# Narrow parameter loads on GpSimd's queue, Newton's steps between modulation units, row sums one per task

### What does this kernel compute?

```python
mod = jax.nn.silu(c) @ w_mod[l] + b_mod[l]
sh1, sc1, g1, sh2, sc2, g2 = jnp.split(mod[:, None, :], 6, axis=-1)
h = rms_norm(x, norm_mix_g[l]) * (1.0 + sc1) + sh1
x = x + g1 * hybrid_mixer(h, ...)      # w_in projection, three attention branches, gates, w_out
h = rms_norm(x, norm_ffn_g[l]) * (1.0 + sc2) + sh2
f = swiglu(h, ...) if l % 2 == 0 else moe_swiglu(h, ...)   # dense, then top-2 of 8 experts
x = x + g2 * f
# after both layers: rms_norm(x, final_norm_g)
```

### What was edited?

- Newton's iteration works on both token tiles at once in three instructions a step, and in the first norm three modulation units stand one before each of its three steps.
- The 13 narrow loads and three of the four gain loads move behind the first norm's column sums on GpSimd's queue; the 13 were on ScalarE's queue.
- The narrow parameters are split at the third unit of the first value group and the lambda exponentials taken at its last unit; before, ScalarE did both at the last and VectorE both at the third.
- Row sums of the modulation (`mod_sum`) follow `scores` of a later task, one a task, and not in tasks 9 to 11; at the end one after each last `gate` or `lift` unit. Quotas of the second layer change.
- A last value or gate unit that begins a task's fill stands ahead of `weigh`; `forget`, `forget_turn` and `cumsum` stand first in their fills.

```diff
-          (1, 1, 1, 1, 1, 1, 2, 2, 2, 2, 2, 2, 2, 2, 2, 2, 2, 1, 1, 2))
+          (1, 1, 1, 1, 1, 2, 2, 2, 2, 2, 2, 2, 2, 2, 2, 2, 2, 2, 1, 0))
...
-    fills[9] = fills[9][:2] + [("forget", None, {})] + fills[9][2:]
+    fills[9] = [("forget", None, {})] + fills[9]
...
         ops += [("scores", None, dict(t=t))]
+        if f[0][0] in ("v", "gate") and f[0][2]["last"]:
+            ops += f[:1]
+            f = f[1:]
+            cut -= 1
         ops += [("weigh", None, dict(t=t))]
...
-    last = places[19][9]
+    last = places[19][4]
+    sums = []
...
         if o[0] == "scores":
-            while done < len(todo) and todo[done][0] == "mod_sum":
-                woven.append(todo[done])
-                done += 1
+            if sums and o[2]["t"] not in (9, 10, 11) and o[2]["t"] > sums[0][0]:
+                woven.append(sums.pop(0)[1])
+            t = o[2]["t"]
         for _ in range(after.get(i, 0)):
...
             woven.append(todo[done])
             done += 1
-        if i == last:
-            woven += todo[done:]
-            done = len(todo)
+            while done < len(todo) and todo[done][0] == "mod_sum":
+                sums.append((t, todo[done]))
+                done += 1
+        if i >= last and sums and o[0] in ("gate", "lift") and o[2]["last"]:
+            woven.append(sums.pop(0)[1])
...
# GpSimd
-                for n, g_ in enumerate((norm_mix_g[0], norm_ffn_g[0], norm_mix_g[1], norm_ffn_g[1])):
+                pool.dma_start(gcol[:, 0, :], norm_mix_g[0].rearrange("(kb p) -> p kb", p=P)).then_inc(gcol_landed, 16)
+            pool.wait_ge(col_sums, 2)
+            with nc.allow_non_contiguous_dma(reason="a few small parameters"):
+                for dst, src in loads:
+                    pool.dma_start(dst, src).then_inc(consts_landed, 16)
+            mod_begin(1, 0, 2)
+                for n, g_ in ((1, norm_ffn_g[0]), (2, norm_mix_g[1]), (3, norm_ffn_g[1])):
                     pool.dma_start(gcol[:, n, :], g_.rearrange("(kb p) -> p kb", p=P)).then_inc(gcol_landed, 16)
...
# ScalarE
-                for dst, src in loads:
-                    act.dma_start(dst, src).then_inc(consts_landed, 16)
...
# ScalarE (and VectorE alike, with lambdas())
+                    if l == 0 and kind == "v" and a["dst"] == 0:
+                        if a["k0"] == 4:
+                            small_parameters()
+                        elif a["last"]:
+                            small_exponentials()
...
# VectorE
-                for _ in range(3):
-                    both([TS(t[:, i:i + 1], y[:, i:i + 1], y[:, i:i + 1], h[:, i:i + 1], ALU.mult, ALU.mult) for i in range(NT)])
-                    both([TS(y[:, i:i + 1], t[:, i:i + 1], 1.5, y[:, i:i + 1], ALU.subtract, ALU.mult) for i in range(NT)])
+                for k in range(3):
+                    if k < len(between):
+                        use(between[k])
+                    step(TT(t, y, y, ALU.mult))
+                    step(TT(t, t, h, ALU.mult))
+                    step(STT(y, t, 1.5, y, ALU.subtract, ALU.mult))
...
-                dve.wait_ge(gcol_landed, 16 * 2 * DEPTH)
+                dve.wait_ge(gcol_landed, 16 * 2 * DEPTH if n else 16)
...
-            norm_factors(0)
-            for u in units[6:12]:
+            norm_factors(0, units[6:9])
+            for u in units[9:12]:
```

More of the change, by code:

```diff
@@ L159, in mixer_ops @@
         fills[t], fills[t + 1] = f[:len(f) // 2], f[len(f) // 2:]
-    fills[9] = fills[9][:2] + [("forget", None, {})] + fills[9][2:]
-    fills[10] = fills[10][:2] + [("forget_turn", None, {})] + fills[10][2:]
-    fills[11] = fills[11][:2] + [("cumsum", None, {})] + fills[11][2:]
+    fills[9] = [("forget", None, {})] + fills[9]
+    fills[10] = [("forget_turn", None, {})] + fills[10]
+    fills[11] = [("cumsum", None, {})] + fills[11]
     ops = qk(0) + va
@@ L197, in mixer_ops @@
         t = o[2]["t"] if o[0] == "scores" else t
-        if t >= 0 and o[0] in ("qk", "v", "gate", "lift", "values"):
+        if t >= 0 and o[0] in ("qk", "v", "gate", "lift", "values") and ops[i + 1][0] != "weigh":
             places.setdefault(t, []).append(i)
@@ L210, in mixer_ops @@
         if o[0] == "scores":
-            while done < len(todo) and todo[done][0] == "mod_sum":
-                woven.append(todo[done])
-                done += 1
+            if sums and o[2]["t"] not in (9, 10, 11) and o[2]["t"] > sums[0][0]:
+                woven.append(sums.pop(0)[1])
+            t = o[2]["t"]
         for _ in range(after.get(i, 0)):
-            while todo[done][0] == "mod_sum":
-                woven.append(todo[done])
-                done += 1
             woven.append(todo[done])
             done += 1
-        if i == last:
-            woven += todo[done:]
-            done = len(todo)
-    assert done == len(todo)
+            while done < len(todo) and todo[done][0] == "mod_sum":
[3 more added lines that the diff above has]
+            woven.append(sums.pop(0)[1])
+    assert done == len(todo) and not sums
     if l + 1 == DEPTH:
@@ L843, in _ @@
             g = nc.gpsimd
+            loads = [
+                (subg[:, 0, :], subln_g[0].partition_broadcast(P)),
+                (subg[:, 1, :], subln_g[1].partition_broadcast(P)),
+                (bf[:, 0, :], b_forget[0].partition_broadcast(P)),
+                (bf[:, 1, :], b_forget[1].partition_broadcast(P)),
+                (wf[:, 0], w_in[0, :, FC:GC].rearrange("(kb p) n -> p kb n", p=P)),
+            ]
+            loads += [(lamv[:, l, k, :], v[l].partition_broadcast(P))
+                      for l in range(DEPTH) for k, v in enumerate((lam_q1, lam_k1, lam_q2, lam_k2))]
             g.memset(rel[:], 0.0).then_inc(rel_cleared, 1)
@@ L868, in _ @@
             with nc.allow_non_contiguous_dma(reason="gains as columns"):
-                for n, g_ in enumerate((norm_mix_g[0], norm_ffn_g[0], norm_mix_g[1], norm_ffn_g[1])):
+                pool.dma_start(gcol[:, 0, :], norm_mix_g[0].rearrange("(kb p) -> p kb", p=P)).then_inc(gcol_landed, 16)
[4 more added lines that the diff above has]
+            mod_begin(1, 0, 2)
+            with nc.allow_non_contiguous_dma(reason="gains as columns, two narrow matrices"):
+                for n, g_ in ((1, norm_ffn_g[0]), (2, norm_mix_g[1]), (3, norm_ffn_g[1])):
                     pool.dma_start(gcol[:, n, :], g_.rearrange("(kb p) -> p kb", p=P)).then_inc(gcol_landed, 16)
-            pool.wait_ge(col_sums, 2)
-            mod_begin(1, 0, 2)
-            with nc.allow_non_contiguous_dma(reason="two narrow matrices"):
                 pool.dma_start(wf[:, 1], w_in[1, :, FC:GC].rearrange("(kb p) n -> p kb n", p=P))\
@@ L982, in _ @@
             bias_loads = [(rel[:, 0:N_BIAS], rel_bias), (buck[:], buckets), (block_sb[:], blocked)]
[L983 to L991, removed]
             with nc.allow_non_contiguous_dma(reason="one small vector"):
@@ L1005, in _ @@
                     squares(i, half)
-            with nc.allow_non_contiguous_dma(reason="a few small parameters"):
-                for dst, src in loads:
-                    act.dma_start(dst, src).then_inc(consts_landed, 16)
             act.wait_ge(bias_rows, 16)
@@ L1032, in small_parameters, with small_exponentials @@
                 A(ident_r[:], ident[:], copy).then_inc(ident_r_made, 1)
+            def small_exponentials():
                 act.wait_ge(lam_sum, 4)
@@ L1055, in mixer @@
                                 .then_inc(bank_read[i], 1)
-                        if l == 0 and a["dst"] == 0:
-                            small_parameters()
                     elif kind == "gate" and a["last"]:
@@ L1837, in step, with norm_factors @@
                 dve.wait_ge(dve_step, count[0])
-            def norm_factors(n):
+            def norm_factors(n, between=()):
                 y, h, t = [stat[:, c:c + NT] for c in (RS, SQ, TMP)]
@@ L1844, in norm_factors @@
                 step(STT(h, h, 0.5 * EPS, stat[:, SQ + NT:SQ + 2 * NT], ALU.add, ALU.add))
-                newton(y, h, t)
+                newton(y, h, t, between)
                 if n == 3:
@@ L1853, in norm_factors, with newton @@
                     TS(diag[:, i, :], ident[:], stat[:, RS + i:RS + i + 1], None, ALU.mult).then_inc(diag_made, 1)
-            def newton(y, h, t):
+            def newton(y, h, t, between=()):
                 step(TS(y.bitcast(I32), h.bitcast(I32), -0.5, float(0x5F3759DF - (1 << 22)) - 2.0 ** 31, ALU.mult, ALU.add))
-                for _ in range(3):
-                    both([TS(t[:, i:i + 1], y[:, i:i + 1], y[:, i:i + 1], h[:, i:i + 1], ALU.mult, ALU.mult) for i in range(NT)])
-                    both([TS(y[:, i:i + 1], t[:, i:i + 1], 1.5, y[:, i:i + 1], ALU.subtract, ALU.mult) for i in range(NT)])
[L1863 to L1868, removed]
+                for k in range(3):
[4 more added lines that the diff above has]
+                    step(STT(y, t, 1.5, y, ALU.subtract, ALU.mult))
             def scales(n):
```

(10 more changed lines are left out.)

### What does the profiler show before the change?

The page is one execution under the profiler, slowest core; times in us unless marked ns, Lnnn a source line. Parts: engine busy times, 40 slices in busy tenths (PEclk is TensorE's granted clock), DMA queues, the critical chain, the costliest instruction groups (busy, mean ns, idle before and its releaser), DMA issues.

```text
span 1949.9 us, 30668 instructions
## 1 busy us (share of the span) xinstructions
PE 1863.8 (96%) x9956; PEld 1573.3 (81%) x9956; DVE 1551.2 (80%) x2025; ACT 1210.0 (62%) x1589; POOL 45.6 (2%) x58
## 2 busy tenths in 40 slices
PE   4999999999999998998999999999999999999996
PEld 3788887799997787887788888888888888888885
DVE  6687777654556874675799999999999999999998
ACT  2444544454445444443588787887878878787784
POOL 3000000000000000000210000000000000000000
PEclk9999999999999998999999999999999999999999
DMA  9877686556665774765599999999999999999993
GB/s 294 257 229 223 214 258 205 167 173 194 183 193 155 196 212 127 214 195 180 185 370 396 370 379 359 381 372 349 381 358 379 377 348 380 352 383 373 340 382 115
DMA packets 327013, 545.84 MB, mean 280 GB/s; under 512 B 20835, under 2 KB 138025, under 8 KB 326937
## 3 DMA queue, kind: packets, MB, share of 16 engines
q1 hardware_dynamic: 318354, 534.85, 80.0%
q0 software_dynamic: 2528, 7.34, 1.1%
q10 hardware_dynamic: 6056, 2.66, 0.6%
HBM read 542.63 MB, written 2.15 MB: 279 GB/s over the span
## 4 chain that ended last, share of the span: by engine, by line
PE 83%; DVE 10%; ACT 3%; issue 3%; DMA 1%; SPq 0%; DVEq 0%; ACTq 0%
PE ps L1285 25%; PE ps L1287 25%; PE ps L1286 25%; DVE w_lo L1914 2%; DVE mod L1924 2%; PE ps L1527 1%; PE ps L1665 1%; ACT prob L1080 1%; PE ps L1482 1%; ACT w_hi L1025 1%; DVE stat L1860 1%; DMA raw<-in_w_mod 1%; DVE stat L1861 1%; PE ps L1502 1%; PE ps L1489 0%
## 5 line engine op out<-in xcount | busy, mean ns | idle before, releaser
L2178 DVE TENSOR_TENSOR e_lo<-e_raw,e_hi 128x1024 fp32r<-128x1024 f32 x672 | 787.3, 1221 | 27.7 <-ACT e_hi L1168 10.0
L1168 ACT ACTIVATE e_hi<-e_raw 128x1024 fp32r<-128x1024 f32 x672 | 703.6, 1062 | 147.5 <-PE ps L1287 146.9
L1285 PE MATMUL ps<-e_hi,xg_hi 128*128 128x512 f32 x896 | 353.6, 395 | 1.1 <-issue 0.6
L1287 PE MATMUL ps<-e_hi,xg_lo 128*128 128x512 f32 x896 | 349.3, 390 | 0.0
L1286 PE MATMUL ps<-e_lo,xg_hi 128*128 128x512 f32 x896 | 348.7, 389 | 0.0
L1914 DVE TENSOR_TENSOR w_lo<-raw,w_hi 128x1024 fp32r<-128x1024 f32 x184 | 219.6, 1200 | 107.9 <-ACT w_hi L1025 104.0
L1285 PE MATMUL ps<-ht_hi,w_hi 128*128 128x256 f32 x864 | 251.8, 291 | 12.7 <-ACT vals L1054 7.1
L1286 PE MATMUL ps<-ht_lo,w_hi 128*128 128x256 f32 x864 | 246.9, 286 | 0.0
L1287 PE MATMUL ps<-ht_hi,w_lo 128*128 128x256 f32 x864 | 246.8, 286 | 0.0
L1025 ACT ACTIVATE w_hi<-raw 128x1024 fp32r<-128x1024 f32 x184 | 188.9, 1035 | 81.5 <-PE ps L1287 57.7
L1287 PEld LDWEIGHTS ps<-e_hi,xg_lo 128*128 128x128 f32 x896 | 168.2, 188 | 35.9
(11 more groups left out here) (252 smaller groups left out, 2264.6 us busy)
## 6 DMA issues: line engine op xcount, KB each, us to landing
e_raw<-in_w_exp_gate SPq DMA_DIRECT2D x224, 512.0 KB, 5.5
e_raw<-in_w_exp_up SPq DMA_DIRECT2D x224, 512.0 KB, 6.0
e_raw<-in_w_exp_down SPq DMA_DIRECT2D x224, 512.0 KB, 5.4
raw<-in_w_in SPq DMA_DIRECT2D x136, 512.0 KB, 5.0
raw<-in_w_mod SPq DMA_DIRECT2D x96, 512.0 KB, 4.9
raw<-in_w_ff_gate SPq DMA_DIRECT2D x22, 512.0 KB, 4.7
raw<-in_w_ff_up SPq DMA_DIRECT2D x22, 512.0 KB, 4.2
raw<-in_w_ff_down SPq DMA_DIRECT2D x22, 512.0 KB, 4.4
```

The costliest lines, as they stand in the source:

```text
L1168: A(e_hi[:, hl, :], e_raw[:, slot, :], copy).then_inc(e_high, 1)
L1285: mm(dst, lhs[0], rhs[0], start=start, stop=False)
L1287: return mm(dst, lhs[1], rhs[0], start=False, stop=stop)
L2178: TT(e_lo[:, k % HE, :], e_raw[:, k % RE, :], e_hi[:, k % HE, :].bitcast(F32), ALU.subtract)\
```

### How fast was the old version?

| | us |
|---|---|
| time, median of 3 runs | 1952.47 (1949.02 to 1953.74) |
| profiled execution, its own time | 1951.8 |
| span of that execution | 1949.9 |
| TensorE busy | 1863.8 (96%) |
| VectorE busy | 1551.2 (80%) |
| ScalarE busy | 1210.0 (62%) |
| GpSimd busy | 45.6 (2%) |

### Did it help?

Run time went down by 1.5%.

The changed kernel takes 1922.59 us (median of 4, 1922.08 to 1923.17) against 1953.11 us before; the ratio is 0.9847, 95% interval 0.983 to 0.9864. Forecast were 1943.5 us and 1936 to 1951: faster, but by over three times as much (30.5 us against 9).

The account below looks back on a forecast made before the run. The prediction took TensorE to bound the kernel. Its terms, 2.5 us (opening) + 1 (first value group) + 7 (mixers) - 1.5 (new small waits), summed to 9 us, so 1943.5 us, range 1936 to 1951 us.

Parts of the forecast that it names:

- TensorE bounds the kernel: Whole kernel: TensorE is busy for 96% of the span; in the two token mixers only its waits count.
- The spread row sums: Mixers: one modulation row sum per attention task, a task late, removes 7 us of 8.3 us of TensorE's waits.
- Moving the forget gate's operations: Mixers: reordering the forget gate was put at zero, as TensorE's own order hardly changes.
- The opening: First about 41 us: shorter Newton steps and a projection load landing sooner by 1 to 2 us, together about 2.5 us.
- The first value group: Exponential and its table load leave the next split's path as half the constants move a unit earlier: about 1 us.
- The rest: New small waits, place not given: 1.5 us taken back from the gain.
- Newton's shorter steps: Opening: three steps over two columns replace four single-column instructions, with modulation units no longer behind them: 0.7 us.
- The way to the other side: Near 59 us: narrow loads issue slowly and end at 73 us, stalling ScalarE and TensorE: 1957 us; chance of slower 0.07.

### Why was the prediction right on the side and wrong on the size?

The main cause of the measured 30.5 us is that TensorE stands still less in the two mixers, and with that runs less often at half clock. Its idle time fell by 16.8 us, and the work lost at half clock, the idle end of the span left out, by 12.0 us (15.4 to 3.4). The mixers' operation order did most of it: that order alone, put into the kernel before, took off 18.0 us (1950.02 to 1932.07). From the changed kernel, with the row sums and the forget chain both put back, 16.4 us are lost; with everything but the mixers' order put back, 9.5. The two do not add up to 30.5, and what is left, with the moved last units in it, was not measured by itself.

- *TensorE bounds the kernel, and its waits in the mixers count.* Right: it is busy for 96% of both spans.
- *The spread row sums are worth 7 us.* Too small. This term was sized by the 8.3 us of waits that the profile put down to them. Put back alone they cost 12.4 us. The waits were real: put back, 6.2 us of them came again, and the one execution with a mean clock of 0.996 took 5.2 us more than the changed kernel. What was missed is the clock: the other three executions, at 0.992, took 7 us more than that one. In the kernel before, the four sums of one task run into 10.2 us at half clock, 5.1 us of work, and the task took 31.1 us instead of 18.1, with some 3.1 us of sums moved to later tasks.
- *The clock.* The sum had no term for it. The profile's row of the granted clock was there, with a lower digit in just one slice of the mixers; in fine windows it holds six stretches at half clock. That omission is the step that failed most widely: 12.0 us in all.
- *Moving the forget gate's operations is worth nothing, since TensorE's own order hardly changes.* Wrong: a term put at nothing, and put back alone these operations cost 10.0 us. The order changes by only two units, but these are the units behind which the shared bank 7 is occupied: TensorE waited 3.4 and 1.2 us there for VectorE to read a turned output. The kernel before has two such waits in its first layer, 1.8 and 1.2 us, and two in its second, 2.1 and 1.2 us; they stand in the same list of TensorE's waits as those of the row sums, and the sum left them out:

```profile
PE ps L1285 <- DVE ot_lo L2039: 3.9, 2, 2.1
PE ps L1384 <- DVE ot_lo L2039: 2.5, 2, 1.2
```

- *The opening gives 2.5 us.* Wrong: the first projection starts at 44.23 us, before at 43.93. The transfers did come sooner, the first projection unit being split at 33.97 us instead of 39.38. But TensorE's own chain (turn of x, column sums, matmuls that only keep it busy, column sums) stands behind the factors of the norm and ended as late before: GpSimd waited for the second sums until 41.34 us there, 42.36 after. The modulation units between Newton's steps delay those factors; with the steps in one piece the first projection starts at 40.97 us, and the median is 2.9 us lower, though the intervals of the ratios overlap.
- *The first value group gives 1 us.* About right as far as the trace tells: its table load is off the path, and the first task's scores were biased at 66.65 us instead of 68.81 although the first projection starts 0.3 us later. Of these 2.5 us, 1.7 are the shorter stretch at half clock that lies there (3.4 us of work lost before, 1.7 after), which leaves 0.8. No run took this step back alone.
- *The rest takes back 1.5 us.* The sign is right: TensorE waits 3.3 us for `prob`, 0.4 before. That the last units moved ahead of `weigh` cause this is not shown: with the mixers' order alone changed, that move included, the waits for `prob` are 0.6 us. No run took that move back alone.
- *Newton's shorter steps count for 0.7 us, in the opening.* Wrong place and, it seems, wrong size. The same code runs in the tasks that norm an output, ahead of the bias that ScalarE's exponentials wait for. In one task the wait for ScalarE's copy of the values fell from 2.17 us to 1.35. In both traces with the old steps half a clock was granted behind that wait, in none of the six with the new ones. Loads, steps and narrow parameters together cost 9.5 us when put back, and in that trace TensorE is busy 8.2 us longer and idle only 2.3 us longer, with six stretches at half clock against two. Which of the three carries how much was not taken apart; that it is the steps is argued from the place, since the moved loads and parameters are used up to about 70 us and three of these stretches begin at 99.6, 123.4 and 666.2 us.
- *The way to the other side* (loads on GpSimd's queue stuck, 1957 us) did not come: 13 issues took from 42.36 to 49.6 us, and ScalarE did not wait for them.

What stays open is whether a wait alone sets the half clock off. Task 11 of the second layer with its four row sums and the same waits took 27.3 us in one trace, at full clock, and 31.1 in another, at half; filling the gaps with matmuls changed the time by 1.2 us, within the intervals.

The Trainium skill, page "TensorE: Matmul & The Clock Gate", section "What's actually happening", describes a gate that lowers the clock unless TensorE was busy of late. This trace agrees in the two levels, 0.50 from 746.4 to 756.6 us and 1.00 on either side, and in what came ahead, waits of TensorE; that the same waits can pass without it, the runs here show beside it.

### What carries over to other kernels?

Where one engine bounds the kernel, read the granted clock beside its waits, in fine windows: a stretch at half clock can cost as much again as the waits ahead of it (5.1 us behind 4.1 us of waits in the task with four row sums). The mean clock of a span is not enough, since it also counts the end, where the engine has no work. Operations that share a bank are best placed where the bank is known to be free, one at a time; a shift of three operations by two units cost 10.0 us here. Before work is put between the steps of a short chain, ask who waits for the end of the chain: here it was TensorE, and three units put there delayed its first projection by 3.3 us.

### What did the runs show of the hardware?

- The half clock is partly chance: one kernel took 1927.81 us at a mean clock of 0.996 and 1934.87 to 1935.15 at 0.992 in its other executions, and the kernel of the changed order had 0.995 in all four.
- Short waits of TensorE can be followed by it: a single wait of 2.17 us in task 3, in both traces that have it; waits of 2.56, 0.78 and 0.78 us among row sums in task 11, in two of three traces. All eight traces have a stretch at half clock (890.4 to 894.0 us in the changed kernel) behind small products of 128x128 with waits of 0.8 and 0.4 us among them.
- GpSimd's queue issued the narrow loads in about 0.5 to 0.9 us each, while on ScalarE's queue before, one of the same loads held it for 4.73 us and the other twelve for 0.36 to 1.5 us each.
